# Decay sums of a two-direction scan from one bf16 product per chunk, and the last two inverse steps issued for both directions in turn

**Trace summary.** The page is one execution under the profiler, slowest core; times in us unless marked ns, Lnnn a source line. Parts: engine busy times, 40 slices in busy tenths (PEclk is TensorE's granted clock), DMA queues, the critical chain, the costliest instruction groups (busy, mean ns, idle before and its releaser), DMA issues.

```text
span 1615.0 us, 35322 instructions; the slowest of 8 cores (1606.7 to 1615.0 us)
## 1 busy us (share of the span) xinstructions
PE 1317.5 (82%) x13090; PEld 817.8 (51%) x13172; DVE 856.3 (53%) x1528; ACT 726.1 (45%) x1484; POOL 471.5 (29%) x576
## 2 busy tenths in 40 slices
PE   0677678998779997699977768899896999769998
PEld 0544223466368886444444442235654788654443
DVE  0447558244736565525554676852554556562456
ACT  3357668364234443222233678854632444332220
POOL 0124101033266765300001330002425666640000
PEclk9999789999979998799999989999997999979999
DMA  9900744442000000635516007026100000045552
GB/s 215 148 17 16 90 54 54 60 63 27 1 14 16 3 16 15 94 57 76 76 27 112 20 12 92 0 30 92 15 13 14 3 16 16 15 60 86 79 79 105
DMA packets 86103, 80.74 MB, mean 50 GB/s; under 512 B 7856, under 2 KB 79536, under 8 KB 85936
## 3 DMA queue, kind: packets, MB, share of 16 engines
q0 software_dynamic: 65728, 58.04, 26.7%
q1 hardware_dynamic: 20208, 20.45, 4.1%
HBM read 125.76 MB, written 10.75 MB: 85 GB/s over the span
## 4 chain that ended last, share of the span: by engine, by line
PE 58%; DVE 11%; ACT 10%; issue 9%; POOL 6%; DMA 4%; another core or an unknown queue 0%; DVEq 0%; ACTq 0%; POOLq 0%
PE pp L802 8%; ACT arena L969 4%; PE pp L797 4%; PE pp L447 4%; DVE arena L1138 4%; PE pp L712 3%; PE pp L529 3%; PE pp L706 3%; PE pp L576 3%; PE pp L812 3%; DMA wr<-w_mod 3%; PE ps L549 2%; DVE arena L1146 2%; PE ps L802 2%; PE pp L619 2%
## 5 line engine op out<-in xcount | busy, mean ns | idle before, releaser
L969 ACT ACTIVATE arena<-pp 128x1024 bf16<-128x1024 f32 x160 | 157.1, 1022 | 42.6 <-PE ps L549 41.8
L802 PE MATMUL pp<-hT,wr 128*128 128x512 bf16 x602 | 146.4, 383 | 0.7
L1138 DVE TENSOR_TENSOR arena<-pp,arena 128x512 f32<-128x512 f32 (+2 forms) x125 | 81.7, 654 | 118.4 <-ACT arena L1119 110.5
L1301 DVE RECIPROCAL scr<-ps 64x512 f32<-64x512 f32 x32 | 107.4, 3355 | 52.4 <-PE ps L549 51.7
L1607 POOL DMA_DIRECT2D wr<-w_in x32 | 28.3, 886 | 355.3 <-PE pp L797 109.0
L529 PE MATMUL pp<-arena 100*128 100x512 bf16 x320 | 99.1, 393 | 29.6 <-ACT arena L969 26.4
L1119 ACT ACTIVATE arena<-pp 128x512 f32<-128x512 f32 x77 | 46.0, 597 | 149.2 <-PE pp L802 147.2
L802 PEld LDWEIGHTS pp<-hT,wr 128*128 128x128 bf16 x616 | 60.9, 99 | 74.7 <-issue 3.5
L549 PE MATMUL ps<-arena 128*128 128x512 bf16 x304 | 94.0, 386 | 3.0 <-ACT arena L969 1.5
L1149 DVE TENSOR_REDUCE arena<-scr 128x8 f32<-128x768 f32 (+2 forms) x68 | 50.4, 741 | 71.1 <-ACT scr L1004 65.8
L1138 DVE TENSOR_TENSOR arena<-arena 128x512 f32<-128x512 f32 (+4 forms) x166 | 81.3, 509 | 7.5 <-DVE arena L1138 0.3
(11 more groups left out here) (348 smaller groups left out, 3139.8 us busy)
## 6 DMA issues: line engine op xcount, KB each, us to landing
wr<-w_in POOLq DMA_DIRECT2D x28, 1024.0 KB, 13.2
wm<-w_mod POOLq DMA_DIRECT2D x16, 512.0 KB, 6.4
wr<-w_br POOLq DMA_DIRECT2D x6, 1024.0 KB, 10.6
wr<-w_mod POOLq DMA_DIRECT2D x4, 1024.0 KB, 39.2
x<-xin SPq DMA_DIRECT2D x8, 512.0 KB, 18.4
wr<-w_o POOLq DMA_DIRECT2D x4, 1024.0 KB, 12.6
y<-x SPq DMA_DIRECT2D x8, 512.0 KB, 2.6
nckv<-arena SPq DMA_DIRECT2D x16, 128.0 KB, 1.7
```

Source lines behind the costliest of these rows:

```text
L802: x = pe.matmul(out=gl[:], lhsT=wgp[:, kc, (oc_ % 4) * 128:(oc_ % 4 + 1) * 128], rhs=hT[:, kc, hf * 512:(hf + 1) * 512], start=(kc == 0), ...
L969: act.activation(out=PT[idx % 2], in_=SP2.tile("S", l, idx)[:], func=AF.Exp, scale=SC).then_inc(*act_attn.up(("PT", l, idx)))
L1138: return dve.tensor_tensor(out=out, in0=in0, in1=in1, op=op)
L1301: dve.reciprocal(out=rden[own], in_=po[ones]).then_inc(*dve_attn.up())
```

**Old kernel.**

| what | value |
| --- | --- |
| time, median of 3 runs (lowest, highest) | 1620.21 us (1615.37, 1717.32) |
| profiled execution, its own time | 1616.49 us |
| its span, slowest core (core 4) | 1615.0 us; all cores 1606.7 to 1615.0 |
| busy share of the span: PE, DVE, ACT, POOL | 82%, 53%, 45%, 29% |
| chain that ended last, by engine | PE 58%, DVE 11%, ACT 10%, issue 9%, POOL 6%, DMA 4% |
| in 30 us of the scan (560 to 590): PE, DVE, ACT, POOL busy | 27.50, 18.25, 14.33, 20.37 us, clock 1.00 |
| the next 30 us (590 to 620) | 22.53, 14.36, 12.45, 18.44 us, clock 0.89 |
| the first 30 us of the scan (440 to 470) | 18.49, 9.93, 9.04, 18.43 us, clock 0.63 |

**Task.**

```python
gc = jnp.cumsum(blk(g), axis=-1)                  # decay sums in a chunk
diff = gc[..., :, None] - gc[..., None, :]
decay = jnp.where(incl, jnp.exp(jnp.where(incl, diff, 0.0)), 0.0)
A = jnp.where(strict, jnp.einsum('nbhid,nbhjd->nbhij', kb, kc) * decay, 0.0)
Tinv = lax.linalg.triangular_solve(A + eye, ...)  # inverse of a unit triangle
u = Tinv @ vb
w = Tinv @ (kb * jnp.exp(gc)[..., None])
...
def step(S, xs):
    v_new = ui - wi @ S
    o = (qi * jnp.exp(gi)[..., None]) @ S + att @ v_new
    S = S * jnp.exp(gl)[..., None] + jnp.einsum('bhcd,bhce->bhde', ki * jnp.exp(gl - gi)[..., None], v_new)
```

**Patch.** The sums of all 8 chunks and 4 heads of a direction are made once per layer as a 96 by 128 tile (three copies of 32 rows). VectorE turns its rows into three bf16 parts: the value rounded, the rest rounded, the rest of that. `Mv` spreads the tile over four heads, with zeros where the row is of another head. `G` of a chunk is then one bf16 product, 96 rows deep and 512 columns wide, with a column that selects the chunk's rows. In the inverse, the first direction's generator ends with two empty rounds, and the second's issues `HP`, and then `PHP`, for both directions, alternating.

```diff
             def g_sums(l):
                 ps = psf[5]
-                w.wait_ge(*dve_gdn.at("gg", l))
+                w.wait_ge(*dve_gdn.at("g3", l))
                 for d in range(2):
                     pe.matmul(out=ps[:, d * 32:d * 32 + 32], lhsT=masks[:, d, :], rhs=gg[:, :, d * 4:d * 4 + 4], start=True, stop=True)
+                for d in range(2):
+                    pe.matmul(out=ps[0:96, 128 + d * 128:256 + d * 128], lhsT=g3[:, d, :],
+                              rhs=masks[:, d, :], start=True, stop=True)
...
             def g_decay(l, s_, d):       # TensorE
...
                 else:
-                    w.wait_ge(*dve_gdn.at("tot", l))
-                for h in range(4):
-                    x = pe.matmul(out=ps[:, h * 128:(h + 1) * 128], lhsT=gg[:, c, d * 4 + h:d * 4 + h + 1].to_broadcast([128, 128]),
-                                  rhs=masks[:, d, :], start=(h == 0), stop=False, skip_group_check=True)
-                x.then_inc(*pe_gdn.up(("G",) + k))
+                    w.wait_ge(*dve_gdn.at("Mv", l, d))
+                pe.matmul(out=ps[:], lhsT=selb[0:96, c:c + 1].to_broadcast([96, 128]), rhs=Mv[d][0:96, :, :], start=True,
+                          stop=False, skip_group_check=True).then_inc(*pe_gdn.up(("G",) + k))
...
             def g_inverse(l, s_, d):     # TensorE
...
-                w.wait_ge(*act_gdn.at(*("P", 4) + k))
+                if d == 0:
+                    yield True
+                    yield True
+                    return
+                for e in range(2):
+                    w.wait_ge(*act_gdn.at("P", 4, l, s_, e))
                 for h in range(4):
-                    x = pe.matmul(out=HI[d][T, h, :], lhsT=HG[d][N, h, :], rhs=P[N, h, :], start=True, stop=True)
-                x.then_inc(*pe_gdn.up(("HP",) + k))
-                yield True
-                w.wait_ge(*dve_gdn.at(*("HP",) + k))
+                    for e in range(2):
+                        x = pe.matmul(out=HI[e][TB[e], h, :], lhsT=HG[e][NB[e], h, :], rhs=Pm[s_ % 2][e][NB[e], h, :], start=True, stop=True)
+                        if h == 3:
+                            x.then_inc(*pe_gdn.up(("HP", l, s_, e)))
+                yield True
+                for e in range(2):
+                    w.wait_ge(*dve_gdn.at("HP", l, s_, e))
                 for h in range(4):
-                    pe.matmul(out=v4(BB[d])[T, h, T], lhsT=P[T, h, :], rhs=identf[T, T], start=True, stop=True)
-                    x = pe.matmul(out=v4(BB[d])[T, h, N], lhsT=P[T, h, :], rhs=HG[d][T, h, :], start=True, stop=True)
-                x.then_inc(*pe_gdn.up(("PHP",) + k))
+                    for e in range(2):
+                        P, T = Pm[s_ % 2][e], TB[e]
+                        pe.matmul(out=v4(BB[e])[T, h, T], lhsT=P[T, h, :], rhs=identf[T, T], start=True, stop=True)
+                    for e in range(2):
+                        P, T, N = Pm[s_ % 2][e], TB[e], NB[e]
+                        x = pe.matmul(out=v4(BB[e])[T, h, N], lhsT=P[T, h, :], rhs=HG[e][T, h, :], start=True, stop=True)
+                        if h == 3:
+                            x.then_inc(*pe_gdn.up(("PHP", l, s_, e)))
                 yield True
...
             def decay_gates(l):          # VectorE
...
+                for d in range(2):
+                    dve.tensor_copy(out=g3[:, d, :].rearrange("p (s c h) -> p s c h", s=3, c=8),
+                                    in_=gg[:, :, d * 4:d * 4 + 4].unsqueeze(1).to_broadcast([128, 3, 8, 4])).then_inc(*dve_gdn.up(("g3", l)))
             def decay_sums(l):           # VectorE
...
+                A, Gs = psf[5][0:96, 128:384].rearrange("p (d c) -> p d c", d=2), gsp[0:96]
+                dve.tensor_copy(out=Gs, in_=A).then_inc(*dve_gdn.up())
+                for lo in (C_LO1, C_LO2):
+                    w.wait_ge(*dve_gdn.now())
+                    stt(A, Gs, colp[0:96, lo:lo + 1], A, ALU.mult, ALU.add).then_inc(*dve_gdn.up())
+                    w.wait_ge(*dve_gdn.now())
+                    dve.tensor_copy(out=Gs, in_=A).then_inc(*dve_gdn.up(("gsp", l)))
...
             def gdn(l):                  # VectorE
+                w.wait_ge(*dve_gdn.at("gsp", l))
+                w.wait_ge(*pe_c.at("c_end", l))
+                for d in range(2):
+                    tt(Mv[d][0:96], colp[0:96, C_HEAD:C_HEAD + 4].unsqueeze(2).to_broadcast([96, 4, 128]),
+                       gsp[0:96, d, :].unsqueeze(1).to_broadcast([96, 4, 128]), ALU.mult).then_inc(*dve_gdn.up(("Mv", l, d)))
```

More of the change, by code:

```diff
@@ L19 @@
 C_NG, C_BMOD, C_CONV, C_BS, C_GON = 0, 8, 32, 95, 99
+C_HEAD, C_LO1, C_LO2, C_SEL = 200, 204, 205, 206
 EPS = 1e-6
@@ L105, in emit @@
     rowpd = din("rowp", [2, NROW])
-    colpd = din("colp", [128, 2 * NCOL])
+    colpd = din("colp", [128, 2 * NCOL + 14])
     bgate = din("bgate", [2, 1024])
@@ L160, in emit @@
         rowp = sb("rowpt", [128, NROW])
-        colp = sb("colpt", [128, 2 * NCOL])
+        colp = sb("colpt", [128, 2 * NCOL + 14])
         ccs = sb("ccs", [128, 8])
@@ L170, in emit @@
         keep = sb("keept", [128, 1])
+        selb = sb("selb", [128, 8], BF16)
         rcos = sb("rcos", [128, 10, 32])
@@ L251, in emit @@
         gg, bet, gt2 = (r.buf([8, 8]) for _ in range(3))
+        g3_at = r.at
         ekl, egl, nbet, gt3 = (r.buf([2, 8, 4]) for _ in range(4))
@@ L259, in emit @@
         gst = gab[:, :, 0:8]
+        g3 = arena[:, g3_at // 2:g3_at // 2 + 384].bitcast(F32).rearrange("p (d r) -> p d r", d=2)
+        gsp = arena[:, TOP // 2:TOP // 2 + 256].rearrange("p (d c) -> p d c", d=2)
         r = Region(arena, TOP)
@@ L312, in emit @@
             a[1] = both(BF16, late=True)
+        Mv = [parts0[3].buf([4, 128], BF16), parts1[2].buf([4, 128], BF16)]
         obb = [row.buf([512], BF16)]
@@ L1417, in decay_gates @@
                 w.wait_ge(*dve_gdn.now())
-                ts(gg, gg, -1.0, ALU.mult).then_inc(*dve_gdn.up(("gg", l)))
+                ts(gg, gg, -1.0, ALU.mult).then_inc(*dve_gdn.up())
+                w.wait_ge(*dve_gdn.now())
+                for d in range(2):
+                    dve.tensor_copy(out=g3[:, d, :].rearrange("p (s c h) -> p s c h", s=3, c=8),
+                                    in_=gg[:, :, d * 4:d * 4 + 4].unsqueeze(1).to_broadcast([128, 3, 8, 4])).then_inc(*dve_gdn.up(("g3", l)))
             def decay_sums(l):
                 w.wait_ge(*act_gdn.at("bet", l))
+                if l == 0:
+                    dve.tensor_copy(out=selb[:], in_=colp[:, C_SEL:C_SEL + 8])
+                w.wait_ge(*act_gdn.at("egl", l))
                 ts(nbet, bet.rearrange("p c (d h) -> p d c h", d=2), -1.0, ALU.mult)
-                w.wait_ge(*act_gdn.at("egl", l))
                 ts(egk[:, 0], egl[:, 0, 2:8:2, :], keep[:, 0:1], ALU.mult)
@@ L1877 @@
     rowp = np.zeros((L, NROW), np.float32)
-    colp = np.zeros((128, L * NCOL), np.float32)
+    colp = np.zeros((128, L * NCOL + 14), np.float32)
+    r96 = np.arange(96)
+    for h in range(4):
+        colp[0:96, C_HEAD + h] = (r96 % 4 == h)
+    colp[0:96, C_LO1] = -(r96 >= 32).astype(np.float32)
+    colp[0:96, C_LO2] = -(r96 >= 64).astype(np.float32)
+    for k in range(8):
+        colp[0:96, C_SEL + k] = (r96 % 32 // 4 == k)
     for l in range(L):
```

**Estimate beforehand.** TensorE was taken to set the pace: about 0.8 us net gain per step, six steps per layer, 5 us per layer, less about 1 us at the scan's start; over two layers 8 us from 1618, so 1610 us, range 1597 to 1622.

**Outcome.** Slower: a run takes 0.76% more time than it did.

The kernel with the change took 1630.6 us (median of 5 runs, 1627.56 to 1722.38), 1.0076 times the kernel before, with a 95% interval of 1.0039 to 1.0113. About 12 us were lost where 8 us of gain were forecast. Times above 1640 us come from executions in which the cores of one die run at a lower clock; the ratios leave these out, and the experiments are also read on cores 0 to 3 alone, as cores 4 to 7 had a lower clock in layer 0's merge in three of their profiles.

A forecast was written before the change was run, and what follows sets the result against it.

The forecast's parts named there:

- G's price: In each scan step, G as two bf16 products issues in some 0.45 us, where its sixteen records took 1.79 us.
- G on the path that sets the step: In mid-scan steps the chain of waits runs through G on TensorE, so a shorter G takes about 1.35 us off each.
- The pairing's prices: In the scan's inverse: HP 0.5 us, PHP 1.1, waits ahead about 0.4 and 1, next step's transposes about 0.5 later.
- The start of the scan: At the scan's start, two VectorE products of Mv at 0.5 us each cost about 1 us per layer.
- The way to the other side: In the scan, paired waits cost some 0.6 us per step more than G gives back; with the longer start, 1628 us.

**Why the prediction was wrong.**

The prediction forecast 1610 us, 8 us less than before; the kernel took 1630.6 us, about 12 us more. Two steps of its sum failed: the preparation of the new operand was left out of it, and the shorter G was counted in full as time saved in each step. The main cause of the measured loss is an item that the sum did not hold at all: the once-per-layer preparation of the new operand, done on VectorE in the middle of the convolution. Of the preparation the prediction priced only the two `Mv` products at the start of the scan, 1 us per layer; the copies of the gate columns, two more products of the sums and the split into bf16 parts it put at nothing. The convolution with branch C went from about 131 to 137 us in each layer, 12.7 us in the two, of about 12 us (a ratio of 1.0076) lost in all. Its largest part is five small operations (2.6 us) that turn the sums into bf16 parts: they stand in VectorE's order ahead of a copy that TensorE waits for, and TensorE's idle time there grew from 2.38 to 4.95 us. On the core and layer that were read, the clock fell behind it (0.57 of full on average over 8 us) and eight products took 3.62 us for 1.89, 4.8 us in all; on cores where the clock had fallen there before the change too, the loss is smaller. With these five operations moved behind the loop of the convolution, the idle time was back at 2.4 us and the time fell from 1.0059 to 1.0008 of the kernel before (inverse steps issued per direction in both). With only the pairing of the inverse steps, and none of the preparation, the stage stayed at 131.0 and 130.3 us. The remaining 2 to 4 us per layer of that stage, the copies of the gate columns, the two more products of the sums and the lower clock behind the waits, were read from traces and not run apart.

Point by point:

- *G's price.* The prediction said that two bf16 products would issue in about 0.45 us where sixteen f32 records took 1.79. They take 0.43 at the full clock. Right.
- *G on the path that sets the step, so 1.35 us less per step.* This step of the argument failed. It took the chain of waits for the only long path. With the short G and the inverse steps issued per direction as before, most middle steps still lasted 23.3 to 23.4 us, as before the change. Two other engines had a path of nearly the same length: in some steps VectorE, whose two state products take 1.14 and 1.52 us beside GpSimd's multiplications, and in the others GpSimd, whose copies of the inverse come behind these multiplications and hold up the recurrence's product U for 1.25 us once G is short. With those copies put ahead of the multiplications the steps fell to 22.0 to 22.3 us, against 22.9 to 23.0 with the same turn and the f32 products: the saving was real, 0.6 to 1.0 us in most steps and not 1.35, and was hidden. The sign was there before the change: that product already waited 0.20 us or more for GpSimd in some middle steps, and in the others the inverse's first X product came 0.3 us later, behind VectorE's long products.
- *The pairing's prices.* The last two inverse steps, issued for both directions in turn, were put at about 0.5 us (HP) and 1.1 (PHP): measured 0.70 and a little over 1. The waits ahead of them, put at 0.4 and 1 us, measured 0.61 and 1.23. The transposes that open the next step were to come 0.5 us later: in most steps they come 0.9 us later (0.47 us more from the last X to HP, 0.46 more from HP to PHP). The mechanism was right, the size off by nearly two.
- *The clock was left out.* The waits of the pairing bring the lower clock into the next step: G then takes 0.85 us, and such steps last 23.7 to 24.5 us. Alone, on the kernel before, the paired steps cost 6 to 8 us per layer, 1.0086 of its time; in the change as a whole less (0.17% and 0.33%). A part of their delay takes the place of the wait for GpSimd: in the paired steps of the two cores read, U waits at most 0.55 us, where it waits 1.44 to 1.74 in about every second step with the short G and no pairing. That this is the whole difference is not shown.
- *The start of the scan, 1 us per layer.* The two `Mv` products took 0.68 us each, not 0.5: the mean of 509 ns that the prediction read mixes five forms, and undisturbed 128x512 products of that group took 0.68 us before the change too. The first G came 1.86 us after the last transposes instead of 0.38; but it stood in a stretch at the lower clock, where the sixteen records had taken 3.72 us, so the mask products began 4.56 us after those transposes, against 4.52. The start is a draw, the term was not.
- *The way to the other side.* The sentence named the paired waits, with 1628 us. The time came close to it by luck, as the cause was another: in the scan gain and loss were a draw (0.7 us in two layers).

Why VectorE's two products stretch: the Trainium skill, page "SBUF — State Buffer", section "SBUF: two separate sides", says that a VectorE operation with two inputs in SBUF and a GpSimd operation that reads SBUF exclude each other on a shared pair of ports. The traces agree: where GpSimd's multiplication began first, VectorE's products took 1.14 and 1.52 us; where VectorE began first, they took 0.68 us each and the multiplication 2.12, for 1.04 in the next one, which met neither.

**What to carry to other kernels.**

Price the preparation of a cheaper operation at the place where it is issued: what stands behind it in that engine's order, and who waits for that. A few small operations can cost more than their own time when TensorE waits behind them and comes back at the lower clock. A chain of waits is one path: before counting a cut on it as gain, look within the same loop step for the next waits on other engines, even of 0.2 us, since these tell what comes next; and a pairing that shortens TensorE's work puts the waits of both partners one behind the other.

**What the runs showed of the hardware.**

The order on GpSimd decides what TensorE's time is worth: the same cut of G shortened the scan by 0.8 to 1.4 us per layer in one order of GpSimd's program and by 4.4 to 4.6 us in the other. And two tiles of the array in turn did run f32 products nearly side by side: sixteen HP records in 0.70 us, where the two directions one after the other had taken 1.11 us from the first start to the last end. And waits of one length at one place were not followed by one clock: behind the same wait of 2.4 us in the convolution TensorE stayed at the full clock in 11 of 16 cases in the kernel before and in 4 of 16 in the kernel with the split moved and the inverse steps per direction.
